# Prompt attention of a hybrid decoder step: each block's value product scaled by exp(-sum over later blocks), and the stage's first transfers in another order

## The edit

The sum over later blocks no longer goes into z. `carry` ends after L814 (and the mask); L824 and `no_keys` are gone, and ACT adds the bias inside `weigh`, which is now one instruction per head. In its place: PE `sum_later(s)` writes minus the sum over later blocks, already repeated on the 64 rows of each head, into the bank `out`; ACT `make_share(s)` takes its exponential into `share`; PE `apply(s)` then overwrites `out` with this block's value product alone; DVE `scale(s)` multiplies `out` by `share` into `part`; POOL `add(s)` adds `part` to `total`, and `gate_pair` reads `total`. A pair's first step has no later blocks: it skips all but a copy of `out` to `total`. `acc` has four buffers instead of three. POOL fetches 5 pages in step 0 and one per step after that (before: 4, then two more per step up to step 8), and waits with its first fetch for the first keys and queries. On SP the sample's small loads and the bias rows go ahead of the values of pair 0, and both gates behind the loads of pair 1.

```diff
-        ones_row, no_keys = st.sb("ones_row", [1, WQ]), st.sb("no_keys", [P, 2, 2, WQ])
+        ones_row = st.sb("ones_row", [1, P])
...
-        t, sp, acc, a = (st.sb(s, [P, n, 2, WQ]) for s, n in (("t", 3), ("sp", 3), ("acc", 3), ("a", 4)))
+        t, sp, acc, a = (st.sb(s, [P, n, 2, WQ]) for s, n in (("t", 3), ("sp", 3), ("acc", 4), ("a", 4)))
+        share, part, total = st.sb("share", [P, WQ]), st.sb("part", [P, 2, WQ]), st.sb("total", [P, 2, WQ])
...
+        opens = lambda s: s % NB == 0
+        shares_to = lambda s: s + 1 - (s // NB + 1)
...
             sync.dma_start(row[:], page_rows_dram).then_inc(table_in, 16)
-            load(0)
-            load_gates(0)
             for dst, src in ((qn, win_dram[Q0 * P:(Q0 + NC) * P, WQ:]), (kn, k_dram[:, SEQ:])):
...
+            load(0)
             load(1)
-            load_gates(1)
+            for i in range(2):
+                load_gates(i)
...
+            def add(s):
+
+                i, _, c, _, _ = where(s)
+                pool.wait_ge(scaled, s + 1)
+                if s >= 1:
+                    pool.wait_ge(totalled, shares_to(s - 1))
+                pool.tensor_tensor(total[:, i % 2, c:], total[:, i % 2, c:], part[:, s % 2, c:], ALU.add
+                                   ).then_inc(totalled, 1)
+
+            clear_total(0)
+            clear_total(1)
             pool.wait_ge(indexed, 1)
+            pool.wait_ge(k_first_in, 16)
+            pool.wait_ge(q_in[0], 16)
             fetched = 0
             for s in range(LAST + 1):
-                todo = min(NPAGE, NP + 2 * s if s < 2 * NP else 3 * NP + s - NP)
+                todo = min(NPAGE, NP + 1 + s)
...
                 if page_group(s, 5) is not None:
                     shift(page_group(s, 5))
+                if 3 <= s < N + 3 and not opens(s - 3):
+                    add(s - 3)
...
-                pool.tensor_tensor(acc[:, s % 3, :, c:], later_sum(s)[:, :, c:], sp[:, s % 3, :, c:], ALU.add
-                                   ).then_inc(summed, 1)
+                if opens(s):
+                    pool.tensor_copy(acc[:, s % 4, :, c:], sp[:, s % 3, :, c:]).then_inc(summed, 1)
+                else:
+                    pool.tensor_tensor(acc[:, s % 4, :, c:], acc[:, (s - 1) % 4, :, c:], sp[:, s % 3, :, c:], ALU.add
+                                       ).then_inc(summed, 1)
...
-                mm = pe.matmul(z[:, s % 3, h, c:WQ], minus[:], later_sum(s)[:, h, c:], start=False,
-                               stop=True, skip_group_check=True)
...
+            def sum_later(s):
+
+                i, _, c, _, _ = where(s)
+                pe.wait_ge(summed, s)
+                pe.wait_ge(scaled, s)
+                for h, half in enumerate(halves):
+                    mm = pe.matmul(out[half, c:WQ], minus[:, half], acc[:, (s - 1) % 4, h, c:], start=True, stop=True,
+                                   skip_group_check=True)
+                mm.then_inc(later_out, 1)
 
             def apply(s):
                 i, kb, c, _, _ = where(s)
-                first, last = s % NB == 0, s % NB == NB - 1
-                if first:
+                if opens(s):
                     pe.wait_ge(v_in[i % 2], i // 2 * 16 + 16)
-                if first and i:
-
-                    pe.wait_ge(gated, i)
-                pe.wait_ge(weights, s + 1)
+                    pe.wait_ge(scaled, s)
+                else:
+                    pe.wait_ge(share_set, shares_to(s))
+                pe.wait_ge(weights, 2 * s + 2)
                 for h, half in enumerate(halves):
                     mm = pe.matmul(out[half, c:WQ], v[:, i % 2, kb, half], a[:, s % 4, h, c:],
-                                   start=first, stop=last, skip_group_check=True)
+                                   start=True, stop=True, skip_group_check=True)
...
                 if s + 1 < N:
                     score(s + 1)
+                if 2 <= s < N + 2 and not opens(s - 2):
+                    sum_later(s - 2)
                 if 1 <= s < N + 1:
                     carry(s - 1, 1)
...
-            def weigh(s):
+            def weigh(s, h):
+                i, _, c, _, _ = where(s)
+                act.wait_ge(carried, 2 * s + 1 + h)
+                if s >= 4:
+
+                    act.wait_ge(used, s - 3)
+                nc.scalar.activation(a[:, s % 4, h, c:], z[:, s % 3, h, c:WQ], ACT.Exp,
+                                     bias=bias[:, 2 * i + h:2 * i + h + 1]).then_inc(weights, 1)
+
+            def make_share(s):
+
                 _, _, c, _, _ = where(s)
...
+                act.wait_ge(later_out, shares_to(s))
+                nc.scalar.activation(share[:, c:], out[:, c:WQ], ACT.Exp).then_inc(share_set, 1)
...
                 if 1 <= s < N + 1:
-                    weigh(s - 1)
+                    weigh(s - 1, 0)
+                if 2 <= s < N + 2 and not opens(s - 2):
+                    make_share(s - 2)
+                if 1 <= s < N + 1:
+                    weigh(s - 1, 1)
...
+            def scale(s):
+
+                i, _, c, _, _ = where(s)
+                dve.wait_ge(used, s + 1)
+                if opens(s):
+                    dve.wait_ge(total_cleared, i + 1)
+                    dve.tensor_copy(total[:, i % 2, c:], out[:, c:WQ]).then_inc(scaled, 1)
+                else:
+                    if s >= 3:
+                        dve.wait_ge(totalled, shares_to(s - 2))
+                    dve.tensor_tensor(part[:, s % 2, c:], out[:, c:WQ], share[:, c:], ALU.mult).then_inc(scaled, 1)
...
             for s in range(LAST + 1):
+                if 3 <= s < N + 3:
+                    scale(s - 3)
                 if s < N:
```

More of the change, by code:

```diff
@@ L663, in attention @@
         bias_in, ones_set, bias_spread, bias_set = (st.sem(s) for s in ("bias_in", "ones_set", "bias_spread", "bias_set"))
[L664 removed]
+        k_first_in, q_scaled, total_cleared = (st.sem(s) for s in ("k_first_in", "q_scaled", "total_cleared"))
         q_in, k_in, v_in, gate_in, stored = ([st.sem(f"{s}{b}") for b in range(2)] for s in (
@@ L669, in attention @@
         used, gated = (st.sem(s) for s in ("used", "gated"))
+        later_out, share_set, scaled, totalled = (st.sem(s) for s in ("later_out", "share_set", "scaled", "totalled"))
         block = st.block()
@@ L772, in _ @@
                     shift(page_group(s, 5))
+                if 3 <= s < N + 3 and not opens(s - 3):
+                    add(s - 3)
                 if s >= N:
                     continue
-                _, _, c, _, _ = where(s)
-                if s % NB == 0:
-                    pool.wait_ge(no_keys_set, s // NB + 1)
+                i, _, c, _, _ = where(s)
+                if opens(s) and i >= 2:
+                    clear_total(i)
                 pool.wait_ge(plus, 2 * s + 2)
-                if s >= 2:
-                    pool.wait_ge(carried, s - 1)
+                if s >= 3:
+                    pool.wait_ge(later_out, shares_to(s - 3))
                 if s >= 1:
@@ L785, in _ @@
                 if next_c < c:
-                    pool.tensor_copy(acc[:, s % 3, :, next_c:c], no_keys[:, s // NB % 2, :, next_c:c])
-                pool.tensor_tensor(acc[:, s % 3, :, c:], later_sum(s)[:, :, c:], sp[:, s % 3, :, c:], ALU.add
-                                   ).then_inc(summed, 1)
+                    pool.memset(acc[:, s % 4, :, next_c:c], 0.0)
+                if opens(s):
[3 more added lines that the diff above has]
+                                       ).then_inc(summed, 1)
         @block.tensor
@@ L813, in carry @@
                 pe.wait_ge(plus, 2 * s + 1 + h)
-                pe.matmul(z[:, s % 3, h, c:WQ], suffix[:], sp[:, s % 3, h, c:], start=False, stop=True,
-                          skip_group_check=True)
+                mm = pe.matmul(z[:, s % 3, h, c:WQ], suffix[:], sp[:, s % 3, h, c:], start=False, stop=True,
+                               skip_group_check=True)
                 if d > c:
-                    pe.matmul(z[:, s % 3, h, c:d], ident[:], masked[:, m:m + d - c], start=False, stop=True,
-                              skip_group_check=True)
@@ L819, in carry @@
[L819 to L823, removed]
-                mm = pe.matmul(z[:, s % 3, h, c:WQ], minus[:], later_sum(s)[:, h, c:], start=False,
-                               stop=True, skip_group_check=True)
-                if h:
-                    mm.then_inc(carried, 1)
+                    mm = pe.matmul(z[:, s % 3, h, c:d], ident[:], masked[:, m:m + d - c], start=False, stop=True,
+                                   skip_group_check=True)
@@ L1036, in gate_pair @@
                     dve.wait_ge(stored[i % 2], i // 2 * 16)
-                dve.tensor_tensor(o[:, i % 2], out[:, 0:WQ], gate[:, i % 2], ALU.mult).then_inc(gated, 1)
+                dve.tensor_tensor(o[:, i % 2], total[:, i % 2], gate[:, i % 2], ALU.mult).then_inc(gated, 1)
             by_head = lambda m: m[:].rearrange("k (n q) -> k n q", q=TS)
@@ L1133, in _ @@
                     bound(s + 1)
```

(6 more changed lines are left out.)

21 lines of the change are left out of this document (11 added, 10 removed).

## The program it belongs to

```python
z = einsum('nqhd,nshd->nhqs', q_blk, k) * d ** -0.5 + bias
mask = key_pos < q_pos
log_1m = where(mask, log_sigmoid(-z), 0)
log_rest = cumsum(log_1m, axis=3, reverse=True) - log_1m
a = where(mask, exp(log_sigmoid(z) + log_rest), 0)
out = einsum('nhqs,nshd->nqhd', a, v)
```

## The kernel as it stood

| what | value |
|---|---|
| time, median of 3 runs | 1287.25 us (1287.18 to 1292.15) |
| the profiled execution: its own time | 1289.86 us |
| its span on the slowest core (core 1) | 1288.0 us |
| spans of all cores | 1261.0 to 1288.0 us |
| PE busy | 1072.5 us, 83% of the span |
| DVE busy | 631.3 us, 49% |
| ACT busy | 532.2 us, 41% |
| POOL busy | 300.8 us, 23% |

### Profiler output for the unedited kernel

How to read it: one execution, slowest core, us unless ns; L and a number is a source line. 1 busy time by engine, 2 the same in 40 slices (tenths; PEclk the granted TensorE clock), 3 DMA queues, 4 the chain that set the end, 5 groups by cost and what they waited for, 6 DMA issues and landing times. The chain is left out here.

```text
span 1288.0 us, 19106 instructions; the slowest of 8 cores (1261.0 to 1288.0 us)
## 1 busy us (share of the span) xinstructions
PE 1072.5 (83%) x7300; PEld 925.1 (72%) x7300; DVE 631.3 (49%) x1299; ACT 532.2 (41%) x1018; POOL 300.8 (23%) x302
## 2 busy tenths in 40 slices
PE   0999799969999999079999999476469995589996
PEld 0999699969898988045555555266368884589996
DVE  3885101223654455247666666325625442456663
ACT  4443101232645445236565656233335543344343
POOL 3441000002211110246666664400136000000000
PEclk9999899988999999589999999789679998798899
DMA  5452212351122110673636341037323421835441
GB/s 146 102 133 89 75 50 99 111 156 49 37 99 81 43 66 6 204 242 116 224 124 216 132 137 34 9 77 142 73 78 81 128 45 34 267 114 166 160 151 35
DMA packets 123125, 139.39 MB, mean 108 GB/s; under 512 B 38538, under 2 KB 98954, under 8 KB 121114
## 3 DMA queue, kind: packets, MB, share of 16 engines
q1 hardware_dynamic: 111082, 93.39, 25.8%
q0 software_dynamic: 9216, 33.56, 7.7%
q10 hardware_dynamic: 2736, 11.23, 2.5%
HBM read 113.05 MB, written 25.09 MB: 107 GB/s over the span
## 5 line engine op out<-in xcount | busy, mean ns | idle before, releaser
L273 PE MATMUL projg_acc<-xh,projg_w_hi 128*128 128x412 f32 (+2 forms) x352 | 124.1, 353 | 11.1 <-POOL projg_w_lo L307 11.1
L274 PE MATMUL projg_acc<-xl,projg_w_hi 128*128 128x412 f32 (+2 forms) x352 | 122.0, 346 | 0.0
L275 PE MATMUL projg_acc<-xh,projg_w_lo 128*128 128x412 f32 (+2 forms) x352 | 121.9, 346 | 0.0
L307 POOL TENSOR_TENSOR projg_w_lo<-projg_w_raw,projg_w_hi 128x1024 fp32r<-128x1024 f32 x12 | 37.9, 3157 | 325.9 <-ACT projg_w_hi L303 325.9
L787 POOL TENSOR_TENSOR attn_acc<-attn_acc,attn_sp 128x528 f32<-128x528 f32 (+1 forms) x60 | 78.5, 1309 | 79.7 <-DVE attn_sp L1122 74.9
L273 PE MATMUL proj_acc<-xh,proj_w_hi 128*128 128x412 f32 (+2 forms) x256 | 86.0, 336 | 11.7 <-DVE proj_w_lo L307 11.7
L814 PE MATMUL attn_z<-attn_sp,consts 128*128 128x264 f32 (+2 forms) x256 | 89.7, 432 | 0.0
L275 PE MATMUL proj_acc<-xh,proj_w_lo 128*128 128x412 f32 (+2 forms) x256 | 85.6, 335 | 0.0
L274 PE MATMUL proj_acc<-xl,proj_w_hi 128*128 128x412 f32 (+2 forms) x256 | 85.6, 334 | 0.0
L754 POOL DMA_INDIRECT attn_kvp<-in_pool,attn_index x64 | 65.3, 1020 | 73.8 <-DVE attn_index L1110 63.2
L273 PE MATMUL finish_acc<-finish_xn_hi,finish_w_hi 128*128 128x272 f32 x256 | 78.1, 305 | 4.9 <-DVE finish_xn_lo L1968 4.9
(11 more groups left out here) (311 smaller groups left out, 2724.9 us busy)
## 6 DMA issues: line engine op xcount, KB each, us to landing
finish_w_raw<-in_w_finish SPq DMA_DIRECT2D x48, 512.0 KB, 3.4
tmp_gdn_kv<-projg_y ACTq DMA_DIRECT2D x8, 1028.0 KB, 5.5
proj_w_raw<-in_w_proj SPq DMA_DIRECT2D x16, 512.0 KB, 4.9
gdn_kv<-tmp_gdn_kv SPq DMA_DIRECT2D x16, 512.0 KB, 4.9
rows_x<-in_x SPq DMA_DIRECT2D x15, 512.0 KB, 4.8
projg_w_raw<-in_w_gdn SPq DMA_DIRECT2D x12, 512.0 KB, 3.8
out_vb<-rows_out SPq DMA_DIRECT2D x16, 260.0 KB, 4.8
out_k<-proj_out SPq DMA_DIRECT2D x4, 1028.0 KB, 4.7
```

The lines of the kernel that those rows point to most:

```text
L273: pe.matmul(out, w_hi(c), x_hi(c), start=(c == 0), stop=False)
L274: pe.matmul(out, w_hi(c), x_lo(c), start=False, stop=False)
L275: mm = pe.matmul(out, w_lo(c), x_hi(c), start=False, stop=(c == KC - 1))
L307: eng.tensor_tensor(self.lo[:, n % self.splits], self.raw[:, n % self.raws], self.hi[:, n % self.splits].bitcast(F32), ALU.subtract).then_ ...
```

## Measured

The kernel now needs 1.5% less time.

The median goes from 1287.25 to 1269.57 us in the comparison on one chip. The ratio is 0.9849, 95% interval 0.982 to 0.9879: by the ratio about 19.5 us off, by the medians 17.7, where 27.5 were forecast. Now and then an execution is disturbed (the cores of a die run slower, at a lower granted clock), as one of the four of the kernel before was here; times and ratios are of the others.

A forecast was written before the change was run, and what follows sets the result against it. PE was taken to bound the middle of the attention stage. Its 31 us gross gain less 14 given back, 17, plus 10.5 at the start made 27.5 us off: 1260 us forecast, range 1243 to 1280.

The forecast's parts named there:

- PE's products: PE's instructions per step: two L824 (1.08 us) lost, one `sum_later` (0.59) gained; with the four opening steps 31 us gross gain.
- What is given back: New waits around the bank `out` and of DVE beside POOL: 0.9 us per four steps, 14 us of PE's gain lost.
- (a): `sum_later` to the next apply, through ACT's `share`: PE stands about 0.2 us in the one step of four without page work.
- (b): Apply to `sum_later`, through DVE's `scale` behind page addition and scan: PE stands 0.3 us once in four steps.
- (c): DVE's two-input work waiting for POOL's longer additions: 0.4 us per four steps.
- The steady gain: Net gain over the attention steps, PE's saving less new waits: 17 us, a step of about 3.7 us.
- The start: First transfers of the attention stage: DVE's 13.9 us wait goes, late values of pair 0 cost 3.4; 10.5 us gained.
- The end: nothing: After the last apply, `scale`, `add` and the last gate lie beside the last group's pages: no time gained or lost.
- The rival that makes it the bound: DVE's two-input instructions also stop POOL, whose step becomes 4.0 us: no steady gain, only the start, 1277 us; chance 0.18.
- the lost start: Values of pair 0 land so late that the first apply comes when before: 17 us alone, 1270 us; chance 0.10.
- The bare rate: PE's round trips all find cover and the values are not late: 45 us gained, 1242 us; chance 0.20.
- slower: DVE loses the lock to POOL's back-to-back `add` and acc, maximum and scan wait: 27 us lost, 1304 us; chance 0.07.

## Review

### Why the prediction was right or wrong

- **PE's products: wrong in size, and this is the step that failed.** "Each step loses two L824, 1.08 us" took their pitch in place, 0.54, as what taking them away saves. Of it 0.10 was PE's change to a smaller tile, which stays with the carry in front. A step loses 2 x 0.44 and gains 0.59, 0.3 instead of 0.49: with the 2 us of the openers about 20 us instead of 31. The timelines of the change, of L824 taken away and of the carries together agree on it.
- **`sum_later` at apply's pitch:** right, 0.59.
- **What is given back: 14 forecast, 8.6 measured.** (a) The wait for `share` was put at 0.2 in one step of four, 3 us; it is 0.8 in all. (b) The wait for `scale` behind the scan, 0.3 in one of four, 5 us; 7.8 measured on core 3, at the place named (the scan moved away: 2.8). About 5 of it are the scan and what else `sum_later` waits for, as on cores 4 to 7; 2.7 come from DVE's late addition of the page values. (c) More waiting of DVE for POOL's additions, 6 us: not where it was put. The maximum and the scan, which were to suffer, keep their means (1241 and 1301 ns; 1248 and 1275 before). What DVE loses beside POOL are the 2.7 us of (b), beside a fetch. This error was of the other sign and hid half of the first: that the whole came out no further off is luck.
- **The steady gain** is 10.9 - 1.6 = 9 us, not 17: a step 3.83, not 3.7. From 20 - 8.6 it would be 11 for all steps of core 3. The first four, counted with the start here, hold about 1 of it; the rest of the difference was not traced (the narrow steps at a pair's start have shorter products to save). The 3.1 to 3.2 us named as a sign for a step without page work is met at 3.13, but by other parts than thought: 0.2 more for the carries, and no 0.2 of waiting for `share`.
- **The start:** -10.3 to the first apply, as forecast (10.5), with the values of pair 0 late as named, by 0.45 on core 3 and 5.98 on core 0. "PE's cold start in these steps stays" missed that part of it moves behind the first apply: 1.6 lost there, 8.7 net.
- **"The end: nothing"** was wrong by 1.6 us: in the last three steps no score lies in the round trip any more, and PE waits for `scale` in them.
- **POOL over 90% busy:** 90% between 575 and 595 (18.10 of 20), 78% between 635 and 655. The rival that makes it the bound falls by the kernel without `add`, though its 1277 lay nearer to the measured time than the 1260 of the forecast; so did the 1270 of the lost start, whose mechanism is not there at all. The rule behind it, that of the Trainium skill, SBUF — State Buffer, section Who interferes with whom (whoever starts first blocks the other), is seen on both sides, but rarely on POOL's. POOL's accumulation takes 1308 ns now and took 1309, for it never starts inside a DVE instruction with two SBUF inputs. POOL's new addition does so three times on core 3 (DVE L1169, the mask on `sp`) and takes 1.00 us in them, where its median is 0.75. The groups by line of the changed kernel (POOL's over the whole stage, DVE's from 570 to 800 us):

```profile
L811 POOL TENSOR_TENSOR attn_acc<-attn_acc,attn_sp 128x528 f32<-128x528 f32 (+1 forms) x60 | 78.5, 1308 | 13.6 <-DVE attn_sp L1163 6.7 <-DVE attn_sp L1169 5.8
...
L1126 DVE TENSOR_TENSOR attn_p_t<-attn_zb,attn_p_t 128x512 f32<-128x512 f32 x16 | 19.9, 1241 | 0.3 <-ACT attn_p_t L1016 0.3
L1139 DVE TENSOR_TENSOR_SCAN attn_p_sum<-attn_p_t,attn_p_sum 128x512 f32<-128x512 f32 x14 | 18.2, 1301 | 0.0
```

The bare rate falls with PE's idle 8.6 us, a lost start with the first apply, and slower with the scans.

### What to carry to other kernels

The pitch of an instruction in place is not what its removal saves: look how long the same instruction takes with another successor, and what the one before it will cost with the new one. An instruction that takes part in a hand-over between engines must not queue behind a long one that nobody waits for; but before two products are put together to save a change of tiling, look which round trip the product between them covers.

### What the runs showed of the hardware

A 128 x 128 product of 264 columns in fp32 between two others of 128 x 128 costs 0.45 us; going into such products from ones with 64 rows or 64 or 32 columns, and out again, costs some 0.10 us each way. It shows only in the pitch, not as idle time of PE in the views. On the core shown the earlier start of the steps did not bring the higher clock forward with it: 0.50 until the first apply, 0.78 behind it, where the kernel before had 1.00 behind its own; core 5 had 1.00 behind its first apply in the change too. And a DVE addition that waits for PE can start up to 1.4 us after PE's last product when POOL has just begun a page fetch, on four cores of the eight above all; on the others it mostly starts 0.07 behind.
